# A two-layer streaming encoder: attention products on 64-row parts of TensorE, values token-major, and another order of the start

**Trace summary.** The page is one execution under the profiler, slowest core; times in us unless marked ns, Lnnn a source line. Parts: engine busy times, 40 slices in busy tenths (PEclk is TensorE's granted clock), DMA queues, the critical chain, the costliest instruction groups (busy, mean ns, idle before and its releaser), DMA issues.

```text
span 2838.9 us, 46935 instructions
## 1 busy us (share of the span) xinstructions
PE 2743.9 (97%) x18628; PEld 2598.0 (92%) x18628; DVE 1787.7 (63%) x2943; ACT 1437.0 (51%) x2337; POOL 520.6 (18%) x487
## 2 busy tenths in 40 slices
PE   8999999999998999999999999999999999999998
PEld 6999999888988998999999999988888889889998
DVE  3544648866789553476654446697767875536765
ACT  4433536467545564465443335455665556545543
POOL 1000206232213320020010001243322133102000
PEclk9999999999999999999999999999999999999999
DMA  4333333343543343345543333333444433433654
GB/s 171 131 122 126 127 130 124 133 139 129 176 127 112 129 143 115 119 143 178 181 146 120 133 119 134 121 131 133 142 150 156 117 109 133 149 107 119 199 180 134
DMA packets 107706, 389.34 MB, mean 137 GB/s; under 512 B 19776, under 2 KB 42176, under 8 KB 76768
## 3 DMA queue, kind: packets, MB, share of 16 engines
q1 hardware_dynamic: 106448, 383.65, 40.3%
q10 hardware_dynamic: 1040, 2.69, 0.2%
HBM read 376.10 MB, written 10.19 MB: 136 GB/s over the span
## 4 chain that ended last, share of the span: by engine, by line
PE 83%; DVE 8%; ACT 4%; issue 2%; POOL 2%; DMA 0%; SPq 0%; DVEq 0%; POOLq 0%; ACTq 0%
PE ps L1684 24%; PE ps L1686 23%; PE ps L1685 23%; POOL proj_a L1247 2%; DVE wr L321 2%; PE ps L1054 1%; ACT wr L314 1%; PE ps L818 1%; PE ps L906 1%; PE ps L1010 1%; DVE shared L1391 1%; PE ps L1040 1%; DVE shared L1399 1%; PE ps L1065 1%; PE ps L1025 1%
## 5 line engine op out<-in xcount | busy, mean ns | idle before, releaser
L314 ACT ACTIVATE wr<-stage 128x1024 fp32r<-128x1024 f32 (+1 forms) x668 | 693.0, 1038 | 1184.1 <-PE ps L1686 1168.5
L321 DVE TENSOR_TENSOR wr<-stage,wr 128x1024 fp32r<-128x1024 f32 (+1 forms) x668 | 827.8, 1239 | 159.8 <-ACT wr L314 155.3
L1684 PE MATMUL ps<-hr_a,wr 128*128 128x384 f32 x1904 | 654.9, 344 | 7.7 <-DVE hr_a L502 2.9
L1686 PE MATMUL ps<-hr_a,wr 128*128 128x384 f32 x1904 | 639.6, 336 | 0.0
L1685 PE MATMUL ps<-hr_a,wr 128*128 128x384 f32 x1904 | 639.5, 336 | 0.0
L1684 PE MATMUL ps<-hr_b,wr 128*128 128x256 f32 x1904 | 554.3, 291 | 12.0 <-DVE wr L321 10.5
L1686 PE MATMUL ps<-hr_b,wr 128*128 128x256 f32 x1904 | 542.4, 285 | 0.0
L1685 PE MATMUL ps<-hr_b,wr 128*128 128x256 f32 x1904 | 542.4, 285 | 0.0
L1684 PEld LDWEIGHTS ps<-hr_b,wr 128*128 128x128 f32 x1904 | 369.0, 194 | 22.2 <-DVE wr L321 12.3
L1684 PEld LDWEIGHTS ps<-hr_a,wr 128*128 128x128 f32 x1904 | 359.2, 189 | 21.9 <-issue 6.0
L1685 PEld LDWEIGHTS ps<-hr_b,wr 128*128 128x128 f32 x1904 | 369.2, 194 | 1.4 <-issue 1.4
(11 more groups left out here) (330 smaller groups left out, 3814.6 us busy)
## 6 DMA issues: line engine op xcount, KB each, us to landing
stage<-in_wgu SPq DMA_DIRECT2D x176, 1024.0 KB, 4.9
stage<-in_wd SPq DMA_DIRECT2D x128, 512.0 KB, 4.2
stage<-in_w_in SPq DMA_DIRECT2D x48, 1024.0 KB, 5.0
stage<-in_wd SPq DMA_DIRECT2D x64, 384.0 KB, 3.6
stage<-in_w_out SPq DMA_DIRECT2D x16, 1024.0 KB, 4.9
proj_a<-in_ic SPq DMA_DIRECT2D x16, 256.0 KB, 5.4
free_b<-bias_table SPq DMA_DIRECT2D x16, 256.0 KB, 4.4
free_b<-in_kc SPq DMA_DIRECT2D x16, 256.0 KB, 4.9
```

What stands on the lines that cost most here:

```text
L314: act.activation(split_of(b, 0), raw_of(b), ACT.Copy).then_inc(w_hi, 1)
L321: dve.tensor_tensor(split_of(b, 1), raw_of(b), split_of(b, 0).bitcast(F32), ALU.subtract).then_inc(w_lo, 1)
L1684: pe.matmul(out, hi[:, k], v[:, 0, k], start=(n == 0), stop=False)
L1686: mm = pe.matmul(out, lo[:, k], v[:, 0, k], start=False, stop=(n == b.nk - 1))
```

**Old kernel.**

| what | value |
|---|---|
| median of 3 runs | 2838.65 us (2836.99 to 2839.5) |
| profiled execution, its own time | 2840.73 us |
| its span | 2838.9 us |
| TensorE products busy | 2743.9 us, 97% |
| VectorE busy | 1787.7 us, 63% |
| ScalarE busy | 1437.0 us, 51% |
| GpSimd busy | 520.6 us, 18% |
| granted TensorE clock, mean | 0.991 of full speed |
| chain that ended last | PE 83%, DVE 8%, ACT 4%, issue 2%, POOL 2% |

**Computes.**

```python
def dsa_block(q, qi, wi, k, v, ki, q_pos, topk, rel_bias):
    B, Q = q.shape[:2]
    L = k.shape[1]
    idx_logits = jnp.einsum('bqhd,bld->bqhl', qi, ki)
    score = jnp.einsum('bqh,bqhl->bql', wi, jax.nn.relu(idx_logits)).astype(jnp.float32)
    k_pos = jnp.arange(L, dtype=jnp.int32)
    admissible = (k_pos[None, :] // CHUNK) <= (q_pos[:, None] // CHUNK)
    score = jnp.where(admissible[None], score, -jnp.inf)
    _, idx = lax.top_k(score, topk)
    gather = jax.vmap(lambda a, i: a[i])
    k_sel = gather(k, idx)
    v_sel = gather(v, idx)
    valid = (idx // CHUNK) <= (q_pos[None, :, None] // CHUNK)
    bias = rel_bias[t5_bucket(idx - q_pos[None, :, None])].astype(jnp.float32)
...
    s = jnp.einsum('bqhgd,bqjhd->bqhgj', q, k_sel).astype(jnp.float32) * (HEAD_DIM ** -0.5) + bias
    s = jnp.where(valid[:, :, None, None, :], s, -jnp.inf)
    p = jax.nn.softmax(s, axis=-1).astype(v.dtype)
    o = jnp.einsum('bqhgj,bqjhd->bqhgd', p, v_sel)
    return o.reshape(B, Q, WIDTH_A)
...
def trunk_layer(x, past, norm_ffn1, ffn1_w_gate_up, ffn1_w_down, norm_mix, w_in, w_out, rel_bias, lb, gnorm,
                conv_w, conv_b, conv_ln_g, conv_ln_b, norm_ffn2, ffn2_w_gate_up, ffn2_w_down):
    x = half_ffn(x, norm_ffn1, ffn1_w_gate_up, ffn1_w_down)
    m, st = token_mixer(rms_norm(x, norm_mix[0]), past, w_in, w_out, rel_bias, lb, gnorm,
                        conv_w, conv_b, conv_ln_g, conv_ln_b)
    x = x + rms_norm(m, norm_mix[1])
    x = half_ffn(x, norm_ffn2, ffn2_w_gate_up, ffn2_w_down)
    return x, st
```

**Change tried.**

- Keys are kept without zero padding: `kk` holds the indexer keys twice, in rows 0 to 63 and 64 to 127, `ka` the keys of the two key heads. Logits and scores are products over 64 rows; two heads in different rows are issued one after the other. Heads are taken in the order 0, 4, 1, 5, 2, 6, 3, 7, and the scores of two units are made in the tick of the first, in banks 5 and 3.
- Values of prompt units come out with tokens on the partitions: the probabilities are the stationary operand, 64 columns of `tok_v` move. They are not normalised before; after the 8 heads of a tile one reciprocal and one scaled copy normalise them (`o_tok`), four transposes and one ScalarE copy bring them back. The pipeline of prompt units is one tick shorter up to the values.
- In group A, attention starts at tick 48 and not 49, the layer norm of the convolution at tick 41 and not 57, and the last 32 taps run two per tick in ticks 23 to 38 and not one per tick in ticks 23 to 54.
- At the start, the first parameters and the first weight tile are requested first, then the tokens in four transfers, then the rest. ScalarE and VectorE split two blocks before the first block and the third within it. The bias table is built in blocks 20 to 27, one head per block, its two halves in different rows and in banks 4 to 7, and is stored in block 28. The clearing of padded keys on GpSimd is gone.

```diff
         ones = sb("ones", [128, 128])
-        kz = sb("kz", [128, 2, SEQ])
-        kiz = sb("kiz", [128, SEQ])
-        kid = sb("kid", [128, TOK])
+        kk = sb("kk", [128, TOK])
+        ka = sb("ka", [128, SEQ])
...
-                self.units = [("p", t, hd) for t in self.prompt for hd in range(8)]
+                self.units = [("p", t, hd) for t in self.prompt for hd in (0, 4, 1, 5, 2, 6, 3, 7)]
...
-                self.os_at = 53 if s else 49
-                self.ln_at = 57
-                self.att = 57 if s else 49
+                self.os_at = 53 if s else 48
+                self.ln_at = 57 if s else 41
+                self.att = 57 if s else 48
...
-                return range(30 + T - 23, 31 + T - 23) if 23 <= T <= 54 else range(0)
+                return range(30 + 2 * (T - 23), 32 + 2 * (T - 23)) if 23 <= T <= 38 else range(0)
...
-                    if n >= 3:
-                        pe.wait_ge(*self.relu_done.at(n - 2))
-                    ki = kid if hd % 2 else kiz
-                    pe.matmul(ps[:, 5 + n % 3, 0:keys_of(t)], pg[:, QI + hd // 2, self.cols(t)], ki[:, 0:keys_of(t)],
-                              start=True, stop=True).then_inc(self.logits.sem, 1)
+                    if n >= 2 and n % 2 == 0:
+                        pe.wait_ge(*self.relu_done.at(n - 1))
+                    r = 64 * (hd % 2)
+                    pe.matmul(ps[:, 5 + n % 3, 0:keys_of(t)], pg[r:r + 64, QI + hd // 2, self.cols(t)],
+                              kk[r:r + 64, 0:keys_of(t)], start=True, stop=True).then_inc(self.logits.sem, 1)
                 if s and 0 <= T - 9 < NS:
...
+                u = self.unit_at(T, 5, "p")
+                if u is not None and u % 8 == 7:
+                    n = u // 8
+                    pe.wait_ge(*self.o_scaled.at(n + 1))
+                    for gg in range(4):
+                        mm = pe.transpose(ps[:, self.out_bank(u), 128 * gg:128 * gg + 128], o_tok[:, 128 * gg:128 * gg + 128],
+                                          ident)
+                    mm.then_inc(self.o_turned.sem, 1)
...
-                if kind == "p":
-                    pe.matmul(ps[:, 5, 0:keys_of(t)], self.pg[:, QA + hd % 4, self.cols(t)], kz[:, hd // 4, 0:keys_of(t)],
-                              start=True, stop=True).then_inc(self.s_done.sem, 1)
-                    return
-                b = t
+                for n in (u, u + 1):
+                    _, t, hd = self.units[n]
+                    r = 64 * (hd // 4)
+                    pe.matmul(ps[:, (5, 3)[n % 2], 0:keys_of(t)], self.pg[r:r + 64, QA + hd % 4, self.cols(t)],
+                              ka[r:r + 64, 0:keys_of(t)], start=True, stop=True).then_inc(self.s_done.sem, 1)
...
                 kind, t, _ = self.units[u]
-                pe.wait_ge(*self.p_ready.at(u + 1))
+                if kind == "p":
+                    pe.wait_ge(*self.exp_done.at(u + 1))
+                else:
+                    pe.wait_ge(*self.p_ready.at(t + 1))
...
-                bank = self.out_bank(u)
-                if kind == "p":
-                    if hd == 0 and t == 2:
-                        pe.wait_ge(*self.o_copied.at(1))
-                    r, gg = 64 * (hd // 4), hd % 4
-                    for kt in range(t + 1):
-                        mm = pe.matmul(ps[r:r + 64, bank, 128 * gg:128 * gg + 128], tok_v[:, kt, r:r + 64],
-                                       self.pt[:, u % 2, 128 * kt:128 * kt + 128], start=(kt == 0), stop=(kt == t))
-                    mm.then_inc(self.pv_done.sem, 1)
-                    return
-                b = t
+                if u % 8 == 0 and t == 2:
+                    pe.wait_ge(*self.o_copied.at(1))
+                r, at = 64 * (hd // 4), 64 * (u % 8)
+                for kt in range(t + 1):
+                    mm = pe.matmul(ps[:, self.out_bank(u), at:at + 64], self.pt[:, u % 2, 128 * kt:128 * kt + 128],
+                                   tok_v[:, kt, r:r + 64], start=(kt == 0), stop=(kt == t))
+                mm.then_inc(self.pv_done.sem, 1)
...
-                    act.activation(kid[64:128, mine], pg[0:64, KI], ACT.Copy).then_inc(self.kid_ready.sem, 1)
-                    act.activation(kiz[0:64, prompt], pg[0:64, KI, 0:g.np], ACT.Copy).then_inc(self.kid_ready.sem, 1)
+                    act.activation(kk[0:64, prompt], pg[0:64, KI, 0:g.np], ACT.Copy).then_inc(self.kid_ready.sem, 1)
+                    act.activation(kk[64:128, mine], pg[0:64, KI], ACT.Copy).then_inc(self.kid_ready.sem, 1)
...
-                    for gg in range(2):
-                        act.activation(kz[64 * gg:64 * gg + 64, gg, prompt], pg[64 * gg:64 * gg + 64, KA, 0:g.np],
-                                       ACT.Copy).then_inc(self.kid_ready.sem, 1)
+                    act.activation(ka[:, prompt], pg[:, KA, 0:g.np], ACT.Copy).then_inc(self.kid_ready.sem, 1)
                 for n in self.logits_at(T):
...
+                u = self.unit_at(T, 6, "p")
+                if u is not None and u % 8 == 7:
+                    act.wait_ge(*self.o_turned.at(u // 8 + 1))
+                    act.activation(pg[:, QA:QA + 4, self.cols(self.units[u][1])],
+                                   ps[:, self.out_bank(u), :].rearrange("p (g i) -> p g i", g=4),
+                                   ACT.Copy).then_inc(self.o_copied.sem, 1)
...
+                u = self.unit_at(T, 4, "p")
+                if u is not None and u % 8 == 7:
+                    self.scale_out(dve, u)
...
-                u = self.unit_at(T, 2)
+                u = self.unit_at(T, 2, "s")
                 if u is not None:
-                    keys = self.keys(u)
+                    n = self.units[u][1]
                     dve.wait_ge(*self.exp_done.at(u + 1))
                     dve.reciprocal(self.norm[:, u:u + 1], self.norm[:, u:u + 1]).then_inc(self.recip_ready.sem, 1)
-                    dve.wait_ge(*self.recip_ready.at(u + 1))
-                    dve.tensor_scalar(self.pb[:, u % 3, 0:keys], self.pb[:, u % 3, 0:keys], self.norm[:, u:u + 1], None,
+                    dve.wait_ge(*self.recip_ready.at(len(self.prompt) + n + 1))
+                    dve.tensor_scalar(self.pb[:, u % 3], self.pb[:, u % 3], self.norm[:, u:u + 1], None,
                                       ALU.mult).then_inc(self.p_ready.sem, 1)
...
+            def scale_out(self, dve, u):
+
+                n = u // 8
+                norm = self.norm[:, 8 * n:8 * n + 8]
+                dve.wait_ge(*self.pv_done.at(u + 1))
+                dve.reciprocal(norm, norm).then_inc(self.recip_ready.sem, 1)
+                dve.wait_ge(*self.recip_ready.at(n + 1))
+                if n:
+                    dve.wait_ge(*self.o_turned.at(n))
+                dve.tensor_tensor(o_tok[:].rearrange("p (h d) -> p h d", h=8),
+                                  ps[:, self.out_bank(u), :].rearrange("p (h d) -> p h d", h=8),
+                                  norm.unsqueeze(2).to_broadcast([128, 8, 64]), ALU.mult).then_inc(self.o_scaled.sem, 1)
...
             def _(sp):
-                for dst, src in ((t_rel, ins["rel_bias"]), (t_hot, ins["bucket_hot"]), (t_lbe[:, 0:4], ins["lb"])):
-                    sp.dma_start(dst, src).then_inc(const_in, 16)
-                for l in range(DEPTH + 1):
+                sp.dma_start(par[:, 0], ins["params"][0]).then_inc(par_first, 16)
+                load_tile(sp, 0)
+                for j in range(4):
+                    sp.dma_start(A.x[:, 2 * j:2 * j + 2], ins["x"][:, 2 * j:2 * j + 2, 0:A.n]).then_inc(x_in_a[j], 16)
+                load_tile(sp, 1)
+                sp.dma_start(cst[:], ins["consts"]).then_inc(ident_in, 16)
+                for l in range(1, DEPTH + 1):
                     sp.dma_start(par[:, l], ins["params"][l]).then_inc(par_in, 16)
                 for k in range(KD):
-                    sp.dma_start(A.x[:, k], ins["x"][:, k, 0:A.n]).then_inc(x_in_a, 16)
-                for n in range(2):
-                    load_tile(sp, n)
-                sp.dma_start(cst[:], ins["consts"]).then_inc(ident_in, 16)
-                for k in range(KD):
                     sp.dma_start(B.x[:, k], ins["x"][:, k, A.n:TOK]).then_inc(x_in_b, 16)
+                for c in range(2):
+                    sp.dma_start(t_rel[64 * c:64 * c + 32], ins["rel_bias"]).then_inc(const_in, 16)
+                    sp.dma_start(t_hot[64 * c:64 * c + 32], ins["bucket_hot"][:, c * HREL:(c + 1) * HREL]).then_inc(const_in, 16)
+                sp.dma_start(t_lbe[:, 0:4], ins["lb"]).then_inc(const_in, 16)
...
             def _(pe):
-                pe.wait_ge(const_in, 48)
-                for h in range(8):
-                    if h >= 4:
-                        pe.wait_ge(table_ready, h - 3)
+                pe.wait_ge(ident_in, 16)
+                pe.wait_ge(zeroed, 1)
+
+                def table_row(h):
+
+                    if h == 0:
+                        pe.wait_ge(const_in, 80)
+                    elif h >= 2:
```

(126 more changed lines are left out.)

36 lines of the change are left out of this document (15 added, 21 removed).

**Predicted.** The prediction took TensorE to bound the kernel. From 2838.65 us it took 6 for the start and 29 for logits and scores, and added 4 for the taps: about 2808 us, range 2792 to 2822.

**After the run.** Run time went down by 1.2%.

| | before | after |
|---|---|---|
| median | 2839.07 us (4 runs, 2836.99 to 2842.08) | 2804.08 us (4 runs, 2802.38 to 2806.7) |
| ratio | | 0.9877, 95% interval 0.986 to 0.9894 |

The kernel is 35.0 us faster (31 were predicted). The sum was right; its terms were not, and their errors lay in opposite directions.

A forecast was written before the change was run, and what follows sets the result against it.

The forecast's parts named there:

- That TensorE bounds the kernel: Whole kernel: TensorE is busy for nearly the whole span, so work taken from its stream ends the kernel earlier.
- The start: Before the first product: it comes near 16 us, 15 us less; bias table costs 9 us in blocks 20 to 27; net minus 6.
- Logits and scores: Attention products in both layers: a 64-row pair over 512 keys saves about 0.9 us; at most 34 us, taken as 29.
- Value products against added transposes: Attention values: same number of products at half the columns, against 32 added transposes; the two counted as cancelling.
- The doubled taps: Group A's mixer, ticks 23 to 38: two convolution taps per tick delay the weight splits; 4 us given back.
- The strongest way to the other side: ScalarE waits for GpSimd's taps: 1.5 us per tick, 16 ticks, both layers, 48 us back, about 2852 us; slower given 0.04.

**Why the sum was right and its terms were not.**

The kernel became 35.0 us faster (2839.07 to 2804.08 us), and the main cause is not one but two of about equal size: the start, 13.6 us (9 to 18 by the interval of its run), and the products of the attention that run in pairs on disjoint rows, 11.4 us (5 to 18). Placing the convolution before the attention gave 4.8 us (2 to 7). What is left, 35.0 - 13.6 - 11.4 - 4.8 = 5.2 us, is uncertain by about 7 us; the value products lie in it, and no run took them alone. The prediction said 31 us in all.

- **That TensorE bounds the kernel, so work taken from its stream ends it earlier: right in the main.** Its busy time fell by 44.6 us and the span by 34.0. It does not hold in the attention of group A. There the score pairs took 2.2 us of work from TensorE in the second layer and the stretch stayed at 129.5 us, since TensorE waits there for ScalarE's copy of the transposed probabilities.
- **The start, predicted at 6 us: right in kind, too small.** The new start alone took the kernel from 2841.77 to 2827.74 us, ratio 0.9952, which is 13.6 of 2839.07 us. The prediction set the first product near 16 us; it came at 13.61, on the constants, as said. The bias table was priced at 9 us inside the blocks; each of the eight blocks is 0.95 us longer in the trace, 7.6 us. The whole first stage, with the table in it, grew only by 4.84 us, since the first block, whose tokens are partly split by the time it begins, is 2.78 us shorter. Nothing was given back later.
- **Logits and scores, predicted at 29 us: the step that failed most.** They were worth 11.4 us: with both kinds of product over all 128 rows again, and all else as changed, the kernel took 2815.89 us, ratio 0.9917 against 0.9877. The prediction took a pair of 64-row products from its first start to the start of the next 64-row product, 0.91 us, and so read it inside the visit (the stay at products of another form than those around them), without the way in and the way out. Read from the last weight product ahead to the second one behind, a pair over 512 keys takes 1.49 us and the padded one took 1.95: 0.46 us saved, not 0.9; over 256 keys it is 0.03. The cost of the visit was measured by putting both heads of a pair in the same rows: 2.35 us for the pair, 0.40 above the padded form, and 2832.37 us for the kernel. The prediction also counted the score pairs of group A in full, and they brought nothing in the second layer and 0.3 us in the first. The Trainium skill, page "TensorEngine Tiling (Array Packing)", section "Key Properties", states that changing the tiling mode, not just the tile, drains the engine. This trace shows a cost of 0.40 us for such a visit, but not that it is a drain. The Trainium skill, page "TensorE: Matmul & The Clock Gate", section "Why this matters for your kernels", states that a single product over 32 rows takes as long as one over 128 and that the gain lies in tiles that run at once. The run with the same rows agrees for 64 rows, and adds the 0.40 us.
- **Value products against added transposes, counted as cancelling: they did not cancel on TensorE.** The prediction set half the moving columns against 32 more transposes. In the trace the columns saved nothing: a unit, which is one tile and one head, saves 0.32 us whether it has one product or four. The likely reason is that its products filled 64 columns of the array between products over 128 and now have the form of their neighbours; no run changed that alone. For 64 units that is 20.5 us, and the transposes of eight tiles cost 0.38 us each, 3.0. Not all of it reaches the end. With the convolution alone moved, the attention of group A took 132.70 and 132.68 us in the two layers and the stretch with the scores of group B 137.64 in each; with everything changed but the 64-row products they took 128.39, 129.50 and 136.57 in each, 9.6 us less in all. These stretches also lost the normalisation on VectorE and a tick, so what each of these is worth stays open, and so does the size: the run times leave 5.2 us, give or take 7.
- **The doubled taps, predicted to cost 4 us: the sign was wrong.** The cost was seen rightly: the recurrence ticks of group A are 4.8 us longer in the second layer. What was left out is what the attention ticks gain when the taps and the layer norm leave them and the silu of the convolution no longer sits between exponentials: ScalarE has 11 us less to do there, with 16 table loads of 1.28 us instead of 20. With the new place of the convolution alone these ticks shrank from 139.96 to 132.68 us, and the kernel gained 4.8 us (ratio 0.9983, 0.9974 to 0.9993).
- **The strongest way to the other side, 1.5 us for each of 16 ticks: did not happen.** It would have been 24 us a layer; in the second layer 4.8 came, and the attention ticks gave 7.3 back.

Against the forecast, 18 us too much on the products stood against 8 us too little on the start, 9 on the convolution and about 5 on what is left. The total was near by luck: the errors cancelled, and they were not small.

**What to carry to other kernels.**

When small products are packed into parts of the array, price the visit and not the product: read from the last full-size product before to the second one behind. Two small products that share their rows, in a stream of full ones, were dearer than their padded form (2.35 against 1.95 us); packing several pairs into one visit should spread this cost, but was not run. Packing pays where the engine is what the others wait for: in the attention of group A it only lengthened a wait. Work that moves to an earlier stage should be counted at both ends: what it costs where it goes, and what it frees where it was, table loads included. A serial set-up phase ahead of the first product is worth moving beside the main stream; here it cost 7.6 us there and the first product came 17.55 us earlier, and no later wait took the gain back.

**What was not expected of the hardware.**

The granted TensorE clock differs between executions of the same stretch of code. Where the second feed-forward of group B in the first layer first turns to its down projection, which the change does not touch, TensorE waits 1.8 us for the last hidden part in both kernels. After, the 14 us with this wait show 77 matmul records at a mean clock of 0.76, part of them at the lower level of 1.2 GHz:

```profile
1262.00:1276.00 14.00, 12.17 (x77) 11.97 (x77) 6.98 (x11) 6.18 (x8) 0.00 (x0) 0.76 0.46 151
```

Before, the same 14 us show 103 at full clock:

```profile
1288.00:1302.00 14.00, 12.18 (x103) 11.97 (x102) 8.62 (x14) 7.12 (x11) 0.00 (x0) 1.00 0.47 156
```

Busy times are equal; only the number of records tells the difference of about 3 us. Such stretches come and go between executions, so a difference of a few us in one stage of a single trace says nothing before the clock beside it is read.
